# A mixer kernel with a 16384-expert layer: one row dot and one hidden tile per eight tokens, and the rest behind the one-hot matrices

## The edit

Three constants change, and one condition that was written for a tail of 8 tiles. PER_STAGE goes from 12 to 8 hidden tiles for every 64 tokens, which makes TAIL 128 - 48 - 48 = 32. One dot stands in a one-hot step instead of two, the tail has 64 dots instead of 12, and the first four expert groups have four each instead of five. SP's reload of the gates of group 1, which stood at the tail's third tile of 8, stands at its 30th of 32.

```diff
-PER_STAGE = 12
+PER_STAGE = 8
...
 ROW_STEPS = TD // BATCH
-ROWS_IN_TAIL, ROWS_FIRST = 12, 5
+ROWS_PER_STEP, ROWS_IN_TAIL, ROWS_FIRST = 1, 64, 4
 U_RING, V_RING = 4, 6
...
 def _row_uses():
 
-    at_step = [[2 * x, 2 * x + 1] for x in range(ROW_STEPS)]
-    tail = list(range(2 * ROW_STEPS, 2 * ROW_STEPS + ROWS_IN_TAIL))
-    rest = list(range(2 * ROW_STEPS + ROWS_IN_TAIL, SLOTS))
+    at_step = [list(range(ROWS_PER_STEP * x, ROWS_PER_STEP * (x + 1))) for x in range(ROW_STEPS)]
+    tail = list(range(ROWS_PER_STEP * ROW_STEPS, ROWS_PER_STEP * ROW_STEPS + ROWS_IN_TAIL))
+    rest = list(range(ROWS_PER_STEP * ROW_STEPS + ROWS_IN_TAIL, SLOTS))
     u_at = {g: rest[ROWS_FIRST * g:ROWS_FIRST * g + ROWS_FIRST] for g in range(len(rest) // ROWS_FIRST)}
...
-                if n == 2:
+                if n == TAIL - 3:
                     for b in range(4):
                         sp.wait_ge(p_hw[b], (KEYS - KEPT) // 4 * 16)
```

## The program it belongs to

```
q = xb @ w_query;  s = q . subkeys                    # two scores lists of 128 keys per head
top 16 of each list, top 16 of their sums -> experts, gates = softmax      # 8 heads x 16 = 128 slots per token
u = u_table[experts]
hid = gelu(einsum('nkd,nd->nk', u, xb)) * gates
y = einsum('nk,nkd->nd', hid, v_table[experts])       # 16384 experts, 128 of them per token
```

## Baseline

| | us |
|---|---|
| median of 3 runs | 3132.17 (3131.17 to 3133.61) |
| profiled execution, its own time | 3126.84 |
| its span in the trace | 3125.0 |
| TensorE busy in the span | 3070.7 (98%) |
| VectorE busy | 2066.3 (66%) |
| ScalarE busy | 1166.5 (37%) |
| GpSimd busy | 777.3 (25%) |

### Profiler output for the unedited kernel

How to read it: one execution, slowest core, us unless ns; L and a number is a source line. 1 busy time by engine, 2 the same in 40 slices (tenths; PEclk the granted TensorE clock), 3 DMA queues, 4 the chain that set the end, 5 groups by cost and what they waited for, 6 DMA issues and landing times.

```text
span 3125.0 us, 44199 instructions
## 1 busy us (share of the span) xinstructions
PE 3070.7 (98%) x16765; PEld 2714.1 (87%) x16765; DVE 2066.3 (66%) x3441; ACT 1166.5 (37%) x1668; POOL 777.3 (25%) x431
## 2 busy tenths in 40 slices
PE   8999999999999899999999999999999999999998
PEld 7788899999999899999998888888887877788887
DVE  6685559998998688888867664544444354346663
ACT  4444334345555433333333223332324344423322
POOL 2302436533333334444420002000003421140000
PEclk9999999999999999999999999999999999999999
DMA  5201346579999999999923323333323311133322
GB/s 166 85 28 53 92 137 198 161 229 356 344 352 346 360 352 392 376 381 373 380 89 94 100 90 97 97 94 100 95 88 97 94 48 41 48 95 93 96 88 95
DMA packets 185741, 538.95 MB, mean 172 GB/s; under 512 B 17536, under 2 KB 75136, under 8 KB 184960
## 3 DMA queue, kind: packets, MB, share of 16 engines
q1 hardware_dynamic: 130496, 376.58, 36.5%
q0 software_dynamic: 36864, 134.23, 11.4%
q10 hardware_dynamic: 18240, 26.26, 2.4%
HBM read 481.92 MB, written 52.69 MB: 171 GB/s over the span
## 4 chain that ended last, share of the span: by engine, by line
PE 87%; DVE 9%; DMA 2%; ACT 1%; issue 1%; SPq 0%; POOL 0%; DVEq 0%; ACTq 0%
PE ring_banks L301 23%; PE ring_banks L303 23%; PE ring_banks L302 22%; PE work_banks L301 3%; PE work_banks L303 3%; PE work_banks L302 3%; PE work_banks L1450 2%; PE ring_banks L1612 1%; PE work_banks L1581 1%; DMA slot<-u 1%; PE work_banks L1584 1%; PE ring_banks L1286 1%; DVE hot L2835 1%; DVE vlo L2920 1%; PE work_banks L1599 1%
## 5 line engine op out<-in xcount | busy, mean ns | idle before, releaser
L301 PE MATMUL ring_banks<-xx,wlo 128*128 128x512 f32 (+2 forms) x2704 | 1000.6, 370 | 9.0 <-DVE wlo L2309 6.7
L303 PE MATMUL ring_banks<-xx,whi 128*128 128x512 f32 (+2 forms) x2704 | 992.1, 367 | 0.0
L302 PE MATMUL ring_banks<-xx,whi 128*128 128x512 f32 (+2 forms) x2256 | 820.9, 364 | 0.0
L1724 ACT ACTIVATE whi<-slot 128x1024 fp32r<-128x1024 f32 x427 | 451.5, 1059 | 899.0 <-DMA slot<-w 572.8
L920 POOL TENSOR_TENSOR wlo<-slot,whi 128x1024 fp32r<-128x1024 f32 x167 | 414.6, 2489 | 1379.8 <-ACT whi L1724 1379.4
L301 PEld LDWEIGHTS ring_banks<-xx,wlo 128*128 128x128 f32 x2704 | 509.9, 189 | 73.0 <-DVE wlo L2309 6.6
L303 PEld LDWEIGHTS ring_banks<-xx,whi 128*128 128x128 f32 x2704 | 509.8, 189 | 63.5
L302 PEld LDWEIGHTS ring_banks<-xx,whi 128*128 128x128 f32 x2256 | 425.8, 189 | 47.1 <-issue 0.2
L2309 DVE TENSOR_TENSOR wlo<-slot,whi 128x1024 fp32r<-128x1024 f32 x260 | 317.3, 1223 | 184.5 <-ACT whi L1724 174.4
L942 POOL DMA_INDIRECT v_row<-v,row_numbers x128 | 190.5, 1488 | 252.6 <-DVE row_sum L2869 205.1
L2103 ACT ACTIVATE vhi<-v 128x1024 fp32r<-128x1024 f32 x128 | 135.0, 1061 | 314.7 <-DMA v<-v 314.0
(11 more groups left out here) (513 smaller groups left out, 4955.1 us busy)
## 6 DMA issues: line engine op xcount, KB each, us to landing
slot<-w SPq DMA_DIRECT2D x301, 512.0 KB, 3.6
slot<-u SPq DMA_DIRECT2D x128, 512.0 KB, 4.9
v<-v SPq DMA_DIRECT2D x128, 512.0 KB, 7.8
gates<-stage SPq DMA_DIRECT2D x47, 512.0 KB, 9.1
early<-early ACTq DMA_DIRECT2D x120, 192.0 KB, 5.4
gbuf<-gates SPq DMA_DIRECT2D x30, 768.0 KB, 8.0
ge<-early SPq DMA_DIRECT2D x30, 768.0 KB, 13.7
hT<-xT SPq DMA_DIRECT2D x8, 256.0 KB, 6.7
```

The lines of the kernel that those rows point to most:

```text
L301: pe.matmul(out, w[1], x[0], start=start, stop=False)
L302: pe.matmul(out, w[0], x[1], start=False, stop=False)
L303: return pe.matmul(out, w[0], x[0], start=False, stop=stop)
L1724: act.activation(whi[s % RING], slot[s % RING], ACT.Copy).then_inc(whr, 1)
```

## Expected

TensorE was taken as the bound, busy 3070.7 of 3125.0 us. Stage +2, tail +21 and recovered waits -9 gave +14, so 3141 us profiled, 3146 us against the median; range 3139 to 3154, 8 in 10 from 3127 to 3167.

## Timing with the edit

New time over old: 1.0051, so slower.

The changed kernel takes 3148.91 us (median of 5 runs, 3143.10 to 3151.19) against 3131.17 us of the kernel before on the same chips (3127.70 to 3133.61). The ratio is 1.0051, with a 95% interval from 1.0041 to 1.0062: slower, by 17.7 us between the medians. The profiled execution has a span of 3147.1 us against 3125.0.

A forecast was written before the change was run, and what follows sets the result against it.

The forecast's parts named there:

- the side that had 0.69: Whole kernel: the chance given to the change making it slower, against 0.15 faster by over 0.2% and 0.16 within.
- Part 1, the stage: One-hot stage: 5.62 us a step, VectorE still hidden, 101 us of tiles moved behind it at no net cost; +2 us.
- The new wait at the stage's boundaries: One-hot stage, four boundaries: ScalarE waits for the last gate piece before copying; 0 to about 5 us each, 2 in all.
- Part 2, the latency loop: Tail: four-buffer gathers and dots set the pace, 4.8 us a tile instead of 4.22 over 32 tiles; +18.6 us.
- Part 2, the bytes: Tail until its last tile starts: 57.3 MB at 387 GB/s take 148 us against 131; +17 us by bytes alone.
- The two bounds: Tail: the latency loop's +18.6 us and the bytes' +17 us, said to lie close together.
- Part 2, the burst: Tail's first five tiles: 4.7 MB of gates added, after SP's wait for a piece; +5 us (0 to 11).
- the lead: Tail: slabs loaded three tiles ahead and low parts ready early; -3 us.
- Part 3: Transition to expert groups: two waits and one clock fall go, the wait ahead of group 1 shrinks 1.1 us; -9.0 us.
- The burst governs the tail: Rival, tail: gates and reloads hold row landings near 9.5 us, 5.5 us a tile over 24 tiles; +34 us; chance 0.20.
- Only bytes count: Rival, tail: rows land in under 6.5 us, DMA reaches some 410 GB/s; -1 us, 3131 us; chance 0.17.
- Faster: Rival, tail: rows don't bind, 32 tiles run at 4.22 us, stalls go; -9 us, 3123 us, or -15; chance 0.13.

The follow-up runs named there:

- the run with two dots: Changed kernel's 8 hidden tiles per 64 tokens, but dots as in the kernel before (two per one-hot step, 12 in the tail); 3160.43 us, ratio 1.0095.
- the spread burst: Changed kernel with SP's and ScalarE's wait moved later and gate pieces sent one every three tail tiles; 3144.38 us, ratio 1.0058 to the kernel before.
- both together: Changed kernel with ring of six in the tail, late wait and gate pieces spread over the tail; 3139.09 us, ratio 1.0025 to the kernel before.
- the run with fewer bytes: Changed kernel with gathers of slots 52 to 111 fetching only half a row; 3129.31 us, ratio 0.9994 to the kernel before.
- the run with 16 dots in the tail: Kernel with 11 tiles per 64 tokens, early v rows and one gate piece a tile, now 16 tail dots, four a group; 3123.82 us, ratio 0.9976.

## Afterwards

### Why the prediction was right, and where it was off

The median of 3146 us was forecast and 3148.9 measured, inside the range and on the side that had 0.69; the +14 us of the sum stand against +17.7 between the medians and +22.1 between the spans, of which 1.3 lie ahead of the stage. The median fits better than the sum does. By the stretches of the two traces the change costs 21.5 us, 101.1 less in the stage, 123.7 more from there to the first group and 1.1 less in the groups. The sum was about 2 us too high for the stage and 9 too low for the tail, and the two medians lie 4 us closer together than the two profiled executions.

- **Part 1, the stage.** Step by step at 5.62 us, and the stage is 101.1 us shorter (368.0 to 266.9), the 24 x 4.22 us that were said to move. VectorE stayed hidden under TensorE; the run with two dots shows what 0.9 us above it costs. The new wait at the stage's boundaries was put at 2 us. ScalarE did wait for pieces four times, 4.3 us in all, and TensorE 0.5 us for ScalarE. The term was 1.5 us too large.
- **Part 2, the latency loop.** 4.8 us a tile were taken, and 4.70 measured over 100 us, at 368 GB/s (369 forecast) and landings of 7.5 us (7.7). The chain of waits names the loop as the path. This was the step that carried the forecast. It holds in cause and in size per tile, but for 23 tiles and not 32: from 975 to 1087 us 559 weight loads, 98.3 us of work, took 112, so the loop cost 13.7 us and not 18.6. The head had another cause.
- **Part 2, the bytes.** The two bounds were said to lie close together, and the runs agree: the wider ring, the spread burst and both together all end at a stretch of 164 to 165 us, at 387 to 391 GB/s, and only the run with fewer bytes freed the tail. That this is the DMA's limit is argued and not shown, since 412 GB/s passed for 150 us in the groups of the run with half the dots. The byte sum itself was some 4 MB short, for SP issues the gates of groups 1 and 2 and the v rows of group 1 before the tail ends.
- **Part 2, the burst.** This is the term that was mis-sized: "+5 us (0 to 11)", with -3 for the lead. In the head TensorE waits 12.0 us, and its clock is 0.93 over 51 us. These 51 us hold 209 weight loads, 36.8 us of work, so 14.2 us are lost, where the loop and the burst together were given some 7. SP's wait (7.9 us) and the two pieces between slabs add up, and the lead of three slabs did not cover both. The whole tail took 163 us, not 156: 28 us over 135 instead of 21.
- **Part 3.** The waits of 1.9 and 4.2 us did go from the transition, but with others in their place, as the head's waits are the same kind at another time. The groups' side fits in number, 544.1 to 543.0 us, the 1.1 of one dot, but partly by luck: the wait ahead of the second group fell by 2.05 us and not 1.1 (to 2.49, not 3.4), and in the run with 16 dots in the tail by 0.4. The one ahead of the first, left alone in the forecast, grew by 1.3.
- **The rivals.** "The burst governs the tail" had a part of the truth in its place (the head) and not over 24 tiles. "Only bytes count" does not describe the changed kernel, whose ring held the DMA at 368 GB/s; with the wider ring the rate came near its 410, at 401, but rows landed in 10.7 us and not under 6.5. "Faster" needed 419 GB/s; the most in the tail over 100 us was 401, and 412 in expert groups.
- **The Trainium skill** (DMA: Bandwidth & Descriptors, Bandwidth) puts the limit of transfers between HBM and SBUF at about 358 GB/s. The same section calls about 358 the rate of a core when both cores of a pair stream, and has 425 GB/s for one core alone with 16 MB transfers. The runs here, on one core, show 375 over 163 us, 387 over 164, 401 over 100 and 412 over 150, all above the first figure and below the second. The measurement decides; the rule of 358 would have made the tail longer by 29 us, and it was 28, but for another reason.

### What to carry to other kernels

When the transfer engines are nearly full over a whole phase, moving work behind other work moves its bytes too: a stretch that is made light does not give its bytes back to a later one, unless transfers are issued ahead. Before taking work out of a stage because its engine looks full, sum the bytes per step on both sides of the move. Count the buffers of a ring against every stretch that uses it: four were too few for two dots a tile, and too few again for six dots a group. And try the small moves at a transition first. Here three of them together (6 tiles instead of 24, a load put into a lighter stretch, one piece per tile) won 0.25%, where the 6 tiles alone won nothing that can be told.

### What the runs showed of the hardware

A gather of 512 KB in 4 KB rows landed at the median in 6.3 us at 276 GB/s, in 7.2 at 304, in 7.5 to 7.7 at 337 to 370, in 8.5 at 390, and in 10.7 at 401 with the ring of six: the wider ring raised the rate by 9% and the landing time by 43%. SP's issue of two gate pieces took 0.44 us each in a quiet queue and 8 us for both at the tail's head, so that a slab load behind them started late before any byte of it was moved; on the chain of waits of the head these issues are 23.6%. One core's DMA carried 412 GB/s for 150 us beside a TensorE without a gap. I had not expected issue itself to be stretched that far.
